# Output-projection tiles in two halves beside chunk scan and attention, and another order of the PSUM banks

### What does this kernel compute?

```python
for l in range(DEPTH):
    h = rmsnorm(x, norm_mix[l])
    proj = (h @ w_in[l]).astype(f32)
    ...
    o_a = gated_deltanet(qa, ka, va, ga, ba, aa, a_conv[l], a_A_log[l], a_dt_bias[l], a_norm[l])  # chunk scan, 8 chunks
    o_b = diff_attention(qb, kb, vb, b_lambda[l], lam_init, rel_bias, b_norm[l])                  # 4 heads, 4 query blocks
    o_c = rglru_block(...)
    o_d = gla(...)
    mix = jnp.concatenate([o_a, o_b, o_c, o_d], axis=-1)
    x = x + mix @ w_out[l]
    ...                                                       # dense FFN, then top-2-of-8 experts

# in diff_attention, for a block of 128 queries
    s = jnp.einsum('bhcqd,bhckd->bhcqk', qblk, kt) + bias
    p = jax.nn.softmax(jnp.where(mask, s, -jnp.inf), axis=-1)
    attn = p[:, :, 0] - lam * p[:, :, 1]
    return jnp.einsum('bhqk,bhkd->bhqd', attn, vt)
```

### What was edited?

The projection tile of mixers c and d is computed in every step, two of its four products in an even step and the other two in the odd step after it. It always uses bank 7, and every other tile of this stage takes the next of banks 0 to 6. The first wait for the projection's weights and its mixers moves from step 1 to step 0. The weighted sum of the head before, and its copy by VectorE, move from the step i = 1 to the step i = 2. The addition to X stays at the start of the even steps.

```diff
--- before.py
+++ after.py
@@ -148,8 +148,17 @@
         for k in keys:
             b = self.next % NBANK
             self.next += 1
-            self.count[b] += 1
-            self.uses[k] = (b, self.count[b])
+            self.take_bank(b, k)
+
+    def take_bank(self, b, k):
+        self.count[b] += 1
+        self.uses[k] = (b, self.count[b])
+
+    def take_but(self, kept, *keys):
+        for k in keys:
+            if self.next % NBANK == kept:
+                self.next += 1
+            self.take(k)
 
     def loop(self, keys, outer=None):
 
@@ -393,19 +402,20 @@
                         bk.take(("q", l, n, t - 1))
                     bk.take(("qt", l, n, t - 1))
         bk.take(("w", l, 0), ("w", l, 1), ("u", l, 0), ("u", l, 1))
+        filler = NBANK - 1
         for n in range(H * NT):
 
             if n % 2 == 0:
-                bk.take(("ws", l, n // 2))
+                bk.take_but(filler, ("ws", l, n // 2))
             elif n // 2 < NC - 1:
-                bk.take(("up", l, n // 2))
-            bk.take(("s", l, n // NT, n % NT, 0), ("s", l, n // NT, n % NT, 1))
+                bk.take_but(filler, ("up", l, n // 2))
+            bk.take_but(filler, ("s", l, n // NT, n % NT, 0), ("s", l, n // NT, n % NT, 1))
             if n > 1:
-                bk.take(("at", l, (n - 2) // NT, (n - 2) % NT))
-            if n % 2:
-                bk.take(("wc", l, n // 4, n // 2 % 2))
-            if n > NT and n % NT == 1:
-                bk.take(("ob", l, n // NT - 1))
+                bk.take_but(filler, ("at", l, (n - 2) // NT, (n - 2) % NT))
+            if n % 2 == 0:
+                bk.take_bank(filler, ("wc", l, n // 4, n // 2 % 2))
+            if n > NT and n % NT == 2:
+                bk.take_but(filler, ("ob", l, n // NT - 1))
         bk.take(("at", l, H - 1, NT - 2))
         bk.take(("ai", l, 0), ("ai", l, 1), ("an", l, 0), ("an", l, 1))
         bk.take(("at", l, H - 1, NT - 1), ("ob", l, H - 1))
@@ -1019,12 +1029,11 @@
                             qkb[r:r + 32, 2 + h // 2, 0:(i + 1) * P], start=True, stop=True), u)
                 if n > 1:
                     turned(l, n - 2)
-                if n % 2:
-                    if n == 1:
-                        pe.wait_ge(sem("mix"), of_layer(l, "mix", 4))
-                        pe.wait_ge(sem("w_out_full1"), 16 * (l + 1))
-                    out_part(l, "wc", n // 4, n // 2 % 2)
-                if h and i == 1:
+                if n == 0:
+                    pe.wait_ge(sem("mix"), of_layer(l, "mix", 4))
+                    pe.wait_ge(sem("w_out_full1"), 16 * (l + 1))
+                out_part(l, "wc", n // 4, n // 2 % 2, range(2, 4) if n % 2 else range(2))
+                if h and i == 2:
                     weigh(l, h - 1)
             turned(l, H * NT - 2)
             scan_end(l)
```

### What does the profiler show before the change?

The page is one execution under the profiler, slowest core; times in us unless marked ns, Lnnn a source line. Parts: engine busy times, 40 slices in busy tenths (PEclk is TensorE's granted clock), DMA queues, the critical chain, the costliest instruction groups (busy, mean ns, idle before and its releaser), DMA issues.

```text
span 2503.6 us, 37881 instructions
## 1 busy us (share of the span) xinstructions
PE 2321.7 (93%) x13936; PEld 2004.1 (80%) x13937; DVE 1563.3 (62%) x1916; ACT 1147.1 (46%) x1495; POOL 248.5 (10%) x152
## 2 busy tenths in 40 slices
PE   8999989999998999988898997999998999989894
PEld 6778646888887777744898997999898999988893
DVE  3576554444542485464786664444886768878886
ACT  3422233221213432232775553434776557777674
POOL 3544100000002444201000000000000000000001
PEclk9999999999999999999999998999999999999997
DMA  5215593222203212003896784555897778989896
GB/s 185 90 34 208 197 308 135 101 100 88 84 12 110 85 50 85 34 1 134 301 352 257 271 282 154 186 199 207 291 353 276 281 284 318 353 308 353 313 349 224
DMA packets 89928, 497.70 MB, mean 199 GB/s; under 512 B 9024, under 2 KB 9296, under 8 KB 56944
## 3 DMA queue, kind: packets, MB, share of 16 engines
q1 hardware_dynamic: 85632, 481.48, 53.5%
q0 software_dynamic: 2304, 8.39, 0.9%
q10 hardware_dynamic: 1920, 6.82, 0.8%
HBM read 480.13 MB, written 51.45 MB: 212 GB/s over the span
## 4 chain that ended last, share of the span: by engine, by line
issue 53%; PE 36%; DVE 7%; POOL 2%; ACT 2%; DMA 1%; POOLq 0%; DVEq 0%; SPq 0%; ACTq 0%
PE ps L694 7%; PE ps L695 7%; PE ps L696 7%; PE ps L1043 4%; PE ps L910 3%; PE ps L893 2%; DVE MIX L1823 1%; PE ps L1001 1%; PE ps L680 1%; DMA X<-in_x 1%; POOL M L1741 1%; DVE M L2124 0%; PE ps L868 0%; POOL X L1745 0%; PE ps L745 0%
## 5 line engine op out<-in xcount | busy, mean ns | idle before, releaser
L2183 DVE TENSOR_TENSOR GUR<-REG,GUR 128x2048 fp32r<-128x2048 f32 x246 | 560.5, 2290 | 159.2 <-ACT GUR L1595 148.1
L1595 ACT ACTIVATE GUR<-REG 128x2048 fp32r<-128x2048 f32 x224 | 428.2, 1915 | 112.0 <-PE ps L1176 77.8
L1162 PE MATMUL ps<-M,REG 128*128 128x144 f32 (+2 forms) x2688 | 377.5, 303 | 28.8 <-issue 28.8
L1162 PEld LDWEIGHTS ps<-M,REG 128*128 128x128 f32 x2688 | 374.5, 194 | 29.8 <-issue 29.8
L1194 PE MATMUL ps<-GUR,HTL 128*128 128x256 f32 x1680 | 217.0, 289 | 12.2 <-DVE GUR L2183 12.2
L1630 ACT ACTIVATE REG<-ps 128x208 f32<-128x208 f32 x224 | 77.1, 344 | 325.7 <-PE ps L1162 197.7
L1194 PEld LDWEIGHTS ps<-GUR,HTL 128*128 128x128 f32 x1680 | 211.7, 196 | 12.9 <-issue 12.9
L1211 PE MATMUL ps<-GUR,HTL 128*128 128x512 f32 x840 | 206.0, 399 | 0.0
L2183 DVE TENSOR_TENSOR DR<-REG,DR 128x2048 fp32r<-128x2048 f32 x67 | 153.5, 2291 | 56.5 <-ACT DR L1595 56.4
L1176 PE MATMUL ps<-M,REG 128*128 128x144 f32 (+2 forms) x1344 | 186.0, 299 | 0.0
L1176 PEld LDWEIGHTS ps<-M,REG 128*128 128x128 f32 x1344 | 183.7, 190 | 0.0
(11 more groups left out here) (322 smaller groups left out, 3676.0 us busy)
## 6 DMA issues: line engine op xcount, KB each, us to landing
REG<-in_moe_gu SPq DMA_DIRECT2D x225, 1024.0 KB, 4.8
REG<-in_moe_d SPq DMA_DIRECT2D x112, 1024.0 KB, 6.5
REG<-in_w_in SPq DMA_DIRECT2D x50, 512.0 KB, 3.9
REG<-in_ffn_gu SPq DMA_DIRECT2D x22, 1024.0 KB, 5.2
moe_in<-in_zeros SPq DMA_DIRECT2D x25, 832.0 KB, 23.8
moe_out<-in_zeros SPq DMA_DIRECT2D x16, 832.0 KB, 55.9
REG<-in_ffn_d SPq DMA_DIRECT2D x11, 1024.0 KB, 4.9
REG<-in_w_out SPq DMA_DIRECT2D x4, 2048.0 KB, 10.4
```

Source lines behind the costliest of these rows:

```text
L1162: ins = mm(ps[j][:, 256 * s:256 * s + width], w[:, s, k, :], xet[:, k, 0:width], start=(k == 0), stop=(k == KD - 1))
L1595: fn(dst[:, 0, :], src, ACT.Copy).then_inc(sem("w_high"), 1)
L2183: return v.tensor_tensor(dst, src, high.bitcast(F32), ALU.subtract)
```

### How long did it take before?

| | us |
|---|---|
| time, median of three runs | 2503.54 (2500.86 to 2504.22) |
| the profiled execution: its own time | 2505.46 |
| the profiled execution: its span | 2503.6 |
| PE busy in the span | 2321.7 (93%) |
| DVE busy in the span | 1563.3 (62%) |
| ACT busy in the span | 1147.1 (46%) |
| projection matmuls, L1043 (256, both halves of the projection) | 592 ns median, first start 280.1, last start 1156.0 |
| weighted sum, L1001 (64 matmuls) | first start 302.3, last start 1123.9 |

### What was expected?

TensorE and VectorE taking turns were taken to bound the changed stage. Saving 7.5 heads x 2.7 = 20 us, less 2 us for waits, gave 2503.5 - 18 = 2485.5 us, range 2474 to 2498.

### What happened to the run time?

Run time went down by 0.84%.

| | before | changed |
|---|---|---|
| time, median us (six runs each) | 2502.64 | 2482.97 (2480.25 to 2490.5) |
| ratio to before, 95% interval | | 0.9916 (0.9899 to 0.9932) |
| profiled execution: span, us | 2503.6 | 2488.6 |
| PE busy, us | 2321.7 (93%) | 2316.2 (93%) |
| four steps of layer 0, us | 20.15 and 19.92 | 16.92 and 17.20 |

The kernel became 0.84% faster by the ratio, 19.7 us by the medians. The last line of the table runs from the first product of the tile `u`, just ahead of the 16 steps, to the first of the products that use the scan's states behind them; the two layers save 10.9 and 7.3 us there, 18.2 us together.

What follows compares the result with a forecast made beforehand.

Steps and rivals of the forecast that it cites:

- the engines took turns: Where the change acts, TensorE and VectorE alternate, neither full: of 20.15 us a head, TensorE is busy 17.7, VectorE 14.0.
- the halves hide behind the softmax in three of four steps: Half a tile, 1.7 us, behind each step's transposes is mostly hidden by VectorE's softmax, about 3.5 us a step.
- no longer follow a whole tile: The weighted sum's 2.35 us, once per head, would cease to stand behind a whole projection tile; no separate saving stated.
- the step i = 2 keeps the half and the sum on the path: In step i = 2, half a tile plus the weighted sum stay on the path, about 4.1 us before the copy.
- 17.4 us a head, with TensorE's floor between 16.0 and 17.7 us: Four steps take 17.4 us, saving 2.7; TensorE's floor is 17.7, or 16.0 if the 5.15 us tile ran in 3.44.
- the clock might fall for the halves too: Rival: slower clock in both tiles' halves, 1.7 us more a head, plus bank waits, ends about 2527 us; slower: 0.07.
- 2 us for the fixed bank and the stage's end: 2 us off the saving for waits at the fixed bank, behind the addition to X (0.67 us), and at the stage's end.
- Three and a half heads of saving in layer 0, four in layer 1: Layer 0's first head waits for X from memory and gives half; 7.5 heads x 2.7 = 20 us saved.

### Why the time was forecast right and the cause was not

The main cause of the gain is the move of the weighted sum and its copy from the step i = 1 to the step i = 2. Alone it brought the kernel to a ratio of 0.9919 (0.9894 to 0.9944), where the whole change measured 0.9916 (0.9899 to 0.9932), 19.7 us. With everything but the halves the ratio was 0.9917 (0.9901 to 0.9933), with the halves as well, measured side by side, 0.9911 (0.9893 to 0.993). Beside the later sum the halves bring nothing that these times can resolve. So the forecast of 2485.5 us came within 3 us of the measured 2482.97 us with the saving put down to a part that the result does not need: the change held both parts, and the sum moved alone gives the same ratio as both together. That is luck in the account, though not in the finding that the engines took turns.

**That the engines took turns, and one head (four steps) took 20.15 us.** Right: TensorE idled for 2.1 to 2.3 us of four steps and VectorE for about 6, and the chain of waits, which follows what set the time, crossed between them at every whole tile.

**That the halves hide behind the softmax in three of four steps, and that this is the gain.** This is the step that failed. The prediction put half a tile, 1.7 us, behind about 3.5 us of VectorE's softmax in each step and let that carry the saving of 2.7 us a head. It said that the 2.35 us of the weighted sum "no longer follow a whole tile", but gave that no term. In the kernel before, the copy stood waiting for the weighted sum for 10.0 us in three heads, the largest wait of VectorE in the stage, since a whole tile and then the sum stood in front of it in one odd step. With whole tiles kept and only the sum moved, that wait was gone, and a head took 17.0 us. The even step had the room: TensorE had no tile in it, and idled before the next step's work. The halves alone, with the sum left where it was, gained as well, 0.9949 (0.9933 to 0.9965) and 18.6 us a head, but the copy still waited 10.0 us, and TensorE's idle time in a head stayed at 2.3 us. In the head of layer 0 that was measured, all of their gain is that TensorE's busy time fell from 17.9 to 16.3 us, as the tile of 5.15 us was gone and the clock stayed at 1.00. The sum moved alone took the same slow tile away (16.3 us busy) and 1.5 us of the idle time as well. The slow tile can be taken away only once, so the two gains don't add up: 0.8% and 0.5% alone, 0.8 to 0.9% together.

**That the step i = 2 keeps the half and the sum on the path, about 4.1 us.** Right as a wait: the chain of the changed kernel has 1.72 and 2.31 us in a row, and the copy waits 5.0 us in three heads where it waited 10.0. With whole tiles this wait is not there at all, since step i = 2 then has the sum and no tile.

**17.4 us a head, with TensorE's floor between 16.0 and 17.7 us.** Measured 16.92 and 17.20 us, with TensorE busy for 16.6. The estimate was 0.2 to 0.5 us too long. The floor was nearer the lower one, as the work of the tile that had taken 5.15 us ran at full clock; one half in each head, begun after a wait for the addition to X, takes 1.98 us instead of 1.72.

**That the clock might fall for the halves too.** It went the other way. Before, the granted clock fell in the tile of the step i = 3, right after TensorE had idled twice, 0.79 and 0.76 us, in about three microseconds, as its timeline shows (start us, us, then the instructions, with the idle time ahead of them in brackets):

```profile
306.57 0.71 PE L957 MATMUL ps<-REG,M 64*128 64x128 f32 x4 [0.79 <-DVE REG L2083]
307.21 1.13 PE L1018 MATMUL ps<-M 32*128 32x512 f32 x4
309.09 0.44 PE L990 MATMUL ps<-cst,M 128*128 128x128 f32 x2 [0.76 <-DVE M L2161]
309.37 5.29 PE L1043 MATMUL ps<-REG,MIX 128*128 128x512 f32 x8
```

Busy time and clock of the kernel before, where the clock is the last but two of the columns, and 0.50 is the level of 1.2 GHz:

```profile
306.00:308.00 2.00, 1.43 (x8) 0.82 (x8) 1.80 (x9) 0.10 (x1) 0.00 (x0) 1.00 1.27 426
308.00:310.00 2.00, 1.24 (x5) 0.47 (x4) 1.82 (x6) 1.37 (x5) 0.00 (x0) 0.88 0.98 320
310.00:312.00 2.00, 2.00 (x4) 0.89 (x3) 1.82 (x8) 0.08 (x1) 0.00 (x0) 0.50 0.68 213
312.00:314.00 2.00, 2.00 (x4) 0.82 (x4) 1.19 (x3) 1.71 (x5) 0.00 (x0) 0.77 0.98 320
```

TensorE was busy for 2.67 of the 4 us from 306 to 310, then the clock stood at 1.2 GHz from 310 to 312, and from 314 to 316 it was 1.00 again, 2.4 GHz. For this tile that is 5.15 - 3.44 = 1.7 us. Of the 3.0 us that the changed kernel saves in a head, TensorE's busy time gives 1.2 (17.8 to 16.6, the slow tile less what the halves add) and its idle time 1.7 (2.2 to 0.5). Filling the gaps with products that serve no purpose, about 19 us of added work, in the kernel whose only other difference from before is the fixed bank, kept the clock at 1.00, with tiles of 3.44 us, and made it 0.4% faster than without them. So the clock is a cause of its own and no side effect. The Trainium skill, TensorE: Matmul & The Clock Gate, section "A second HAM failure mode: psum-queue depth-cycling", describes, for another kind of kernel, short idles between groups of matmuls that make the clock swing between its two levels. By that rule, the trace agrees: 5.15 and 3.44 us for the same eight matmuls.

Which idle times bring the clock down is not settled. The kernel with the fixed bank alone, in the order of before, has the same two idles in its third head, 0.63 and 0.76 us, and there the tile right behind them ran at full clock (3.60 us, where the timeline above has 5.29), while the next tile, behind an idle of 0.92 us, was slow (4.75 us in the chain):

```profile
329.84 0.44 PE L1000 MATMUL ps<-cst,M 128*128 128x128 f32 x2 [0.76 <-DVE M L2171]
330.11 3.60 PE L1053 MATMUL ps<-REG,MIX 128*128 128x512 f32 x8
```

And with the halves alone, 2.3 us idle in a head of layer 0, 1.3 us of it in one piece, went with a clock of 1.00.

**2 us for the fixed bank and the stage's end.** With bank 7 kept for whole tiles, and nothing else changed, the ratio was 0.9994 (0.998 to 1.0009), no cost. Beside the halves TensorE waited 1.3 us for the addition to X in 60 us.

**Three and a half heads of saving in layer 0, four in layer 1.** For a head in the middle layer 1 does save as much: from one weighted sum to the next it went from 20.07 and 20.31 us to 16.92 and 17.21, in layer 0 from 19.89 and 20.17 to 16.92 and 17.20. For the whole stage it came out the other way round, 10.9 us in layer 0 and 7.3 in layer 1. The prediction let only layer 0 wait for X, but in layer 1 too the chain has a wait of 8.3 us for X from memory; the first tile behind it ran at the low clock in both kernels, and a half took 3.62 us there in the changed one. Most of the difference lies behind the last of these sums: from there to the end of the stage layer 0 went from 15.1 to 9.4 us, layer 1 from 13.3 to 10.6. One known piece of that is the last whole tile of the kernel before, 5.13 us in layer 0 and 3.44 in layer 1.

What stays open: whether the halves add anything beside the later sum. A head takes 17.0 us with them and without. The traces of layer 0 show the stage 1.2 to 1.4 us shorter with them, mostly at its start, those of layer 1 show nothing steady (76.2 and 76.3 us against 76.1 and, with the bank as before, 74.5), and the times don't resolve it. Open is also at which tile the clock falls.

### What carries over to other kernels?

Before work is split finer, look at which step holds two long pieces in a row on one engine while the next step has room. Moving one of them by a step can give the whole gain, as it did here (0.9919 against 0.9916). When a change bundles an order and a granularity, give each a term of its own in the forecast, since a right sum can hide a wrong cause. Price idle time of TensorE between tiles twice where the clock column dips, once as idle time and once as the slower tile behind it, and count the slower tile once only when two parts of a change would both take it away.

### What did the runs show of the hardware?

Two idles of 0.8 us within about three microseconds came ahead of a clock at half level in the middle heads of layer 0, and the tile behind them took 5.15 us instead of 3.44. The same pair of idles did not bring it in every head: with bank 7 kept for whole tiles and nothing else changed, one such tile ran at a clock of 1.00 and took 3.60 us by the timeline, where the slow ones have 5.29. With the tile in halves and the sum left where it was, 2.3 us of idle time in a head of layer 0 went with a clock of 1.00. Adding about 19 us of matmuls in the gaps shortened the whole kernel by 0.4%. A single product of 384 columns, put into a gap, took 0.84 to 0.91 us of the chain, where one of 512 columns within a run of four takes 3.44 / 4 = 0.86 us; no run has a single product of 512 columns, so how much of this is the columns and how much the standing alone is not shown.
